# Where a LayerNorm's weight and bias are applied: in the norm that stores the rows, or in the pass that reads them

**Trace summary.** How to read it: one execution, slowest core, us unless ns; L and a number is a source line. 1 busy time by engine, 2 the same in 40 slices (tenths; PEclk the granted TensorE clock), 3 DMA queues, 4 the chain that set the end, 5 groups by cost and what they waited for, 6 DMA issues and landing times.

```text
span 2276.7 us, 30888 instructions; the slowest of 8 cores (2268.8 to 2276.7 us)
## 1 busy us (share of the span) xinstructions
PE 2195.9 (96%) x10900; PEld 1031.6 (45%) x10900; DVE 1316.8 (58%) x2025; ACT 582.8 (26%) x883; POOL 382.9 (17%) x448
## 2 busy tenths in 40 slices
PE   2989999999999999998999999999999999999997
PEld 1434444444444555554444444444444444444443
DVE  4316976767675776546678765545454545454524
ACT  4114111111111111145666671111111111111110
POOL 4003311111111110102443442101010101010101
PEclk8999999999999999999999999999999999999998
DMA  9994433433332434635975567312121212121300
GB/s 246 187 212 137 138 145 95 146 96 136 103 139 84 162 116 134 156 94 142 240 187 167 147 155 176 93 65 84 65 83 65 84 65 84 65 84 65 102 1 37
DMA packets 124823, 272.33 MB, mean 120 GB/s; under 512 B 10432, under 2 KB 58688, under 8 KB 124544
## 3 DMA queue, kind: packets, MB, share of 16 engines
q1 hardware_dynamic: 86640, 157.55, 23.7%
q0 software_dynamic: 29392, 97.79, 16.7%
q10 hardware_dynamic: 8640, 15.02, 1.8%
HBM read 232.04 MB, written 75.51 MB: 135 GB/s over the span
## 4 chain that ended last, share of the span: by engine, by line
PE 91%; DMA 3%; DVE 2%; issue 2%; ACT 1%; SPq 1%; POOL 0%; DVEq 0%; ACTq 0%; POOLq 0%
PE ps L314 53%; PE ps L321 25%; PE ps L408 4%; PE ps L339 3%; PE ps L348 3%; DMA t_hT<-scr_n 1%; DMA t_W<-adaT 1%; PE ps L377 1%; DVE t_stt L748 1%; PE ps L364 1%; PE ps L382 1%; PE ps L391 0%; SPq L1222 0%; DMA t_W<-wgu 0%; DVE t_xs L833 0%
## 5 line engine op out<-in xcount | busy, mean ns | idle before, releaser
L314 PE MATMUL ps<-t_hT,t_W 128*128 128x512 bf16 (+1 forms) x5968 | 1238.9, 370 | 8.1 <-ACT t_xs L702 6.5
L314 PEld LDWEIGHTS ps<-t_hT,t_W 128*128 128x128 bf16 x5968 | 583.8, 98 | 660.3 <-issue 15.6
L321 PE MATMUL ps<-t_W,t_aT 128*128 128x512 bf16 x2860 | 621.1, 379 | 2.9 <-DVE t_aT L744 2.9
L744 DVE TENSOR_TENSOR t_aT<-ps,t_sg 128x512 bf16<-128x512 f32 (+1 forms) x374 | 248.0, 664 | 568.0 <-ACT t_sg L535 567.9
L535 ACT ACTIVATE t_sg<-ps 128x512 bf16<-128x512 f32 (+1 forms) x374 | 216.1, 578 | 1281.4 <-PE ps L314 1226.1
L321 PEld LDWEIGHTS ps<-t_W,t_aT 128*128 128x128 bf16 x2860 | 279.7, 98 | 340.2 <-issue 4.6
L1055 POOL TENSOR_TENSOR t_rs<-t_rs,t_mhalf 128x1 f32<-128x1 f32 x187 | 162.3, 868 | 1402.8 <-DVE t_rs L755 1402.0
L748 DVE BATCH_NORM_STATS2 t_stt<-t_xs 128x6 f32<-128x512 f32 x366 | 234.4, 682 | 27.5 <-DMA t_xs<-x_c 9.6
L988 DVE TENSOR_TENSOR ps<-ps,t_gate 128x512 f32<-128x512 f32 x122 | 84.7, 695 | 185.5 <-PE ps L321 185.5
L541 ACT ACTIVATE t_hT<-t_hT,t_msc 128x512 bf16<-128x512 bf16 (+1 forms) x124 | 86.5, 779 | 160.7 <-DMA t_hT<-scr_n 160.7
L408 PE MATMUL ps<-t_W,t_aT 128*128 128x512 bf16 x512 | 115.7, 379 | 0.0
(11 more groups left out here) (125 smaller groups left out, 1061.0 us busy)
## 6 DMA issues: line engine op xcount, KB each, us to landing
t_xs<-scr_x SPq DMA_DIRECT2D x92, 512.0 KB, 4.4
scr_x<-t_xs POOLq DMA_DIRECT2D x65, 512.0 KB, 3.1
t_xs<-x_c SPq DMA_DIRECT2D x57, 512.0 KB, 4.7
t_xs<-adaT SPq DMA_DIRECT2D x48, 512.0 KB, 4.4
t_W<-wgu POOLq DMA_DIRECT2D x44, 512.0 KB, 11.7
out_c<-t_xs POOLq DMA_DIRECT2D x32, 512.0 KB, 3.0
scr_n<-t_xs ACTq DMA_DIRECT2D x53, 256.0 KB, 2.0
t_hT<-scr_n SPq DMA_DIRECT2D x52, 256.0 KB, 6.1
```

Of the source, the lines that this page charges most:

```text
L314: ins = e.matmul(ps[:, b + gu, 0:T], lhsT=W[:, o:o + 128], rhs=H[0][:, 0:T // 32, kc, :], start=(kc == 0), stop=(kc == 7))
L321: ins = e.matmul(ps[:, k, :], lhsT=aT[:, fc, b * 128:(b + 1) * 128], rhs=W[:, o:o + 512], start=(fc == 0), stop=(fc == NFC - 1))
L744: e.tensor_tensor(out=aT[:, fc, 0:T], in0=ps[:, b + 1, 0:T], in1=sgt[:, fc % 2, 0:T], op=ALU.mult).then_inc(*up("act", (f, t, fc)))
```

**Old kernel.**

| | us |
|---|---|
| time, median of 3 | 2341.96 (2276.84 to 2382.01) |
| time of the profiled execution | 2278.2 |
| its span, slowest core | 2276.7 |
| PE busy (share of the span) | 2195.9 (96%) |
| VectorE (DVE) busy | 1316.8 (58%) |
| ScalarE (ACT) busy | 582.8 (26%) |
| GpSimd (POOL) busy | 382.9 (17%) |
| chain that ended last | PE 91%, DMA 3%, DVE 2% |

**Computes.**

```python
ALPHA, LN_EPS = 2.0 ** 0.25, 1e-5                      # x: (4, 8192, 1024) float32
def _ln_stats(x):
    mu = jnp.mean(x, axis=-1, keepdims=True)
    var = jnp.mean(jnp.square(x - mu), axis=-1, keepdims=True)
    return (x - mu) * lax.rsqrt(var + LN_EPS)
def layer_norm(x, g, b):
    return _ln_stats(x) * g + b
def modulate(x, shift, scale):                          # shift, scale: (B, D), from c
    return _ln_stats(x) * (1.0 + scale[:, None, :]) + shift[:, None, :]
def swiglu(h, w_gate, w_up, w_down):                    # 1024 -> 2816 -> 1024
    return (jax.nn.silu(h @ w_gate) * (h @ w_up)) @ w_down
...
    h = modulate(x, sh1, sc1)
    y = swiglu(h, ffn1_w_gate[l], ffn1_w_up[l], ffn1_w_down[l])
    x = layer_norm(ALPHA * x + 0.5 * g1[:, None, :] * y, ln1_g[l], ln1_b[l])
    h = modulate(x, sh2, sc2)
    y = token_mix(h, w_in[l], attn_sinks[l], pool_w_mix[l], pool_scale[l], w_out[l])
    x = layer_norm(ALPHA * x + g2[:, None, :] * y, ln2_g[l], ln2_b[l])      # x2
    h = modulate(x, sh3, sc3)
    y = swiglu(h, ffn2_w_gate[l], ffn2_w_up[l], ffn2_w_down[l])
    x = layer_norm(ALPHA * x + 0.5 * g3[:, None, :] * y, ln3_g[l], ln3_b[l])
```

**Change tried.** The mixer's norm now stores only (x - mean) * rstd, made by one VectorE instruction (`mix_norm`) after GpSimd's root; ScalarE's scaling (`mix_scale`) and GpSimd's addition (in `mix_finish`) are gone. The weight in `crow` and the bias, which after the mixer stands in `nwide`, are applied where x2 is used: by `affine` on VectorE for rows (new step `r0`, and for the four early rows in the mixer), and by `res_step` on GpSimd for residuals, at the chunks that `res_steps` names. Row steps of the third pass move so that they hold three steps each; in its first tile the rows have buffers 0 to 3 and each residual is loaded after that row's store. The load of the third gate moves into the mixer, and the order of loads in the third pass changes.

```diff
--- before.py
+++ after.py
@@ -97,12 +97,20 @@
     tiles = TILES0 if f == 0 else TILES1
     if t + 1 == len(tiles) or (f == 0 and t == 1):
         return []
+    if f == 1:
+        j, ph = divmod(fc - 9, 3) if t == 0 else divmod(fc - 4, 4)
+        return [("r%d" % ph, tiles[t + 1][j])] if 0 <= j < len(tiles[t + 1]) and ph < 3 else []
     if t == 0:
-        late = {10: "10", 11: "20", 13: "11", 14: "21", 21: "12 13 22 23"} if f == 0 else {
-            12: "10", 13: "20", 14: "11", 15: "21", 18: "12", 19: "22", 20: "13", 21: "23"}
+        late = {10: "10", 11: "20", 13: "11", 14: "21", 21: "12 13 22 23"}
         return [("r" + s[0], tiles[1][int(s[1])]) for s in late.get(fc, "").split()]
     j, ph = divmod(fc - 5, 4)
     return [("r%d" % (ph + 1), tiles[t + 1][j])] if fc >= 5 and ph < 2 and j < len(tiles[t + 1]) else []
+
+
+def res_steps(t, at):
+
+    first = [(17, 18), (20, 21), ((0, 0), (0, 1)), ((1, 0), (1, 1))] if t == 0 else [(6, 7), (10, 11), (14, 15), ((0, 1), (1, 0))]
+    return [(ph, TILES1[t][b]) for b in range(4) for ph in range(2) if first[b][ph] == at]
 
 
 def chunk_steps(f, t, fc):
@@ -138,9 +146,9 @@
     return {-1: [("p5", 31), ("p6", 31)], 0: [("p1", 32), ("p2", 32)], 1: [("p3", 32), ("p4", 32)], 2: [("p5", 32), ("p6", 32)]}.get(n, [])
 
 
-def row_slot(j):
-
-    return 4 - j % 2
+def row_slot(j, f=0, t=0):
+
+    return j if (f, t) == (1, 0) else 4 - j % 2
 
 
 def row_ends(blks):
@@ -612,12 +620,6 @@
                 e.wait_ge(*at("logden", n))
                 e.activation(out=den, in_=den, func=AF.Exp, scale=-1.0).then_inc(*up("recip", n))
 
-            def mix_scale(n):
-                k, s = mix_slot(n), n % 4
-                e.wait_ge(*at("centre", ("mix", n)))
-                e.wait_ge(*at("root", ("mix", n)))
-                e.activation(out=xs[k][:], in_=xs[k][:], func=AF.Copy, scale=rs[:, s, 1:2]).then_inc(*up("scaled", n))
-
             def seam(b, h):
                 if (b, h) == (0, 0):
                     qk(-1, 4, 1)
@@ -674,7 +676,7 @@
                             e.wait_ge(*at("attn", 31))
                         silu(f, t, fc)
                         for blk in stores.get(fc, []):
-                            store_row(f, blk, row_slot(tiles[t + 1].index(blk)))
+                            store_row(f, blk, row_slot(tiles[t + 1].index(blk), f, t))
                         if f == 0 and t == 1:
                             j, ph = divmod(fc, 2)
                             if 0 < fc < 9 and ph == 0:
...
@@ -720,8 +722,6 @@
                         silu(1, 0, 2 * i)
                     if n + 1 < NOWN:
                         attend(n + 1)
-                    if n:
-                        mix_scale(n - 1)
                     for kind, j in pb:
                         values(4 * t + 5 + j) if kind == "v" else qk(t + 1, j)
                     if t == 7:
...
@@ -763,6 +762,12 @@
                     e.wait_ge(*at("flip", spare[-1]))
                 e.tensor_scalar(out=nrow[2], in0=x, scalar1=mv[:, s, 0:1], scalar2=rs[:, s, 1:2], op0=ALU.subtract,
                                 op1=ALU.mult).then_inc(*up("norm", tag))
+
+            def affine(x, shift, tag):
+
+                e.tensor_tensor(out=x, in0=x, in1=crow[:], op=ALU.mult).then_inc(*up("x2_g", tag))
+                e.wait_ge(*at("x2_g", tag))
+                e.tensor_tensor(out=x, in0=x, in1=shift, op=ALU.add).then_inc(*up("x2", tag))
 
             def flip(d, tag):
 
@@ -797,11 +802,16 @@
 
             def step(f, t, kind, blk):
 
-                if kind in ("r1", "r2"):
+                if kind[0] == "r":
                     j = (TILES0 if f == 0 else TILES1)[t + 1].index(blk)
-                    k, s, tag = row_slot(j), 4 + j, ("row", f, blk)
-                    if kind == "r1":
+                    k, s, tag = row_slot(j, f, t), 4 + j, ("row", f, blk)
+                    if kind == "r0":
                         e.wait_ge(*at(f"xld{k}", tag))
+                        if (t, j) == (0, 0):
+                            e.wait_ge(*at("nwide", "lnb1"))
+                        affine(xs[k][:], nwide, tag)
+                    elif kind == "r1":
+                        e.wait_ge(*(at(f"xld{k}", tag) if f == 0 else at("x2", tag)))
                         sums(xs[k][:], s, tag)
                         meanvar(s, LN_EPS, tag)
                     else:
@@ -901,10 +911,11 @@
                 sums(xs[mix_slot(n)][:], n % 4, ("mix", n))
                 meanvar(n % 4, EPS_POST, ("mix", n))
 
-            def mix_centre(n):
-                if n == 0:
-                    e.wait_ge(*at("c_ln"))
-                centre(xs[mix_slot(n)][:], n % 4, crow[:], ("mix", n))
+            def mix_norm(n):
+                k, s = mix_slot(n), n % 4
+                e.wait_ge(*at("root", ("mix", n)))
+                e.tensor_scalar(out=xs[k][:], in0=xs[k][:], scalar1=mv[:, s, 0:1], scalar2=rs[:, s, 1:2], op0=ALU.subtract,
+                                op1=ALU.mult).then_inc(*up("mixnorm", n))
 
             def mix_resid(n):
                 k, b = mix_slot(n), spot.get(("out", n), 0)
@@ -988,7 +999,7 @@
                             e.tensor_tensor(out=ps[:, k + h, :], in0=ps[:, k + h, :], in1=gate[:, h * 512:(h + 1) * 512],
                                             op=ALU.mult).then_inc(*up("gated", (f, t, b, h)))
                             if h == 1:
-                                e.wait_ge(*at(f"xld{b}", ("res", f, blks[b])))
+                                e.wait_ge(*(at(f"xld{b}", ("res", f, blks[b])) if f == 0 else at("res_x2", blks[b])))
                                 e.wait_ge(*at("gated", (f, t, b, 1)))
                                 e.tensor_tensor(out=xs[b][:], in0=pair(k), in1=xs[b][:], op=ALU.add).then_inc(*up("resid", (f, blks[b])))
                             if f == 0 and t == last0:
@@ -1015,7 +1026,7 @@
                             e.wait_ge(*at("act", (1, 0, 2 * i)))
                         denom(n + 1)
                     if n:
-                        mix_centre(n - 1)
+                        mix_norm(n - 1)
                     if n + 1 < NOWN:
                         attn(n + 1)
                     if t == 7:
@@ -1025,8 +1036,14 @@
                         step(0, last0, kind, blk)
                     if 8 <= n < 24:
                         j, ph = divmod(n - 8, 4)
-                        if ph == 2:
+                        if ph == 1:
                             e.wait_ge(*at(f"x2ld{j % 2}", j))
+                            if j == 0:
+                                e.wait_ge(*at("c_ln"))
+                                e.wait_ge(*at("gate", "lnb1"))
+                            affine(x2_v[j % 2], gate[:], ("row2", j))
+                        elif ph == 2:
+                            e.wait_ge(*at("x2", ("row2", j)))
                             sums(x2_v[j % 2], 4 + j, ("row2", j))
                             meanvar(4 + j, LN_EPS, ("row2", j))
                         elif ph == 3:
...
@@ -1087,13 +1104,20 @@
                     e.dma_start(out=scr_n[1][blk], in_=xs[2][:].bitcast(BF16)[:, 0:D] if blk == 32 else nrow[blk % 2]).then_inc(*up(
                         "nxt_last" if blk == 32 else f"nxt{blk % 2}", blk, 16))
 
+            def res_step(t, ph, blk):
+                x = xs[TILES1[t].index(blk)][:]
+                if ph == 0:
+                    e.wait_ge(*at(f"xld{TILES1[t].index(blk)}", ("res", 1, blk)))
+                    if blk == 0:
+                        e.wait_ge(*at("nwide", "lnb1"))
+                    e.tensor_tensor(out=x, in0=x, in1=crow[:], op=ALU.mult).then_inc(*up("res_g", blk))
+                else:
+                    e.wait_ge(*at("res_g", blk))
+                    e.tensor_tensor(out=x, in0=x, in1=nwide, op=ALU.add).then_inc(*up("res_x2", blk))
+
             def mix_finish(n):
                 k = mix_slot(n)
-                e.wait_ge(*at("scaled", n))
-                if n == 0:
-                    e.wait_ge(*at("gate", "lnb1"))
-                e.tensor_tensor(out=xs[k][:], in0=xs[k][:], in1=gate[:], op=ALU.add).then_inc(*up("shifted", n))
-                e.wait_ge(*at("shifted", n))
+                e.wait_ge(*at("mixnorm", n))
                 e.dma_start(out=scr_x2[n], in_=xs[k][:]).then_inc(*up(f"xst{k}", ("x2", n), 16))
 
             def cast_mix(n):
@@ -1145,6 +1169,8 @@
                             first_root(fc // 2, ("third", fc // 2))
                         for kind, blk in chunk_steps(f, t, fc):
                             step(f, t, kind, blk)
+                        for ph, blk in res_steps(t, fc) if f == 1 else []:
+                            res_step(t, ph, blk)
                         if f == 0 and t == last0 and fc == 6:
                             e.wait_ge(*at("gateup", (0, last0, 4)))
                             e.dma_start(out=page(0, 5), in_=w_in_d).then_inc(*up("w_in", None, 16))
@@ -1154,6 +1180,8 @@
                         for h in range(2):
```

(73 more changed lines are left out.)

**Effect.** New time over old: 0.9967, so close to no change.

| | before | after |
|---|---|---|
| time, median of the timed runs, us | 2341.96 | 2270.66 |
| lowest time, us | 2276.84 | 2268.54 |
| span of the profiled execution, slowest core, us | 2276.7 | 2267.0 |
| ratio after / before (95% interval) | | 0.9967 (0.9957 to 0.9978) |

The medians stand 71 us apart, but the timed executions of either kernel scatter upward by far more than the change is worth, and the ratio compares undisturbed ones alone: 0.33% of 2277 us is 7.5 us.

The account below looks back on a forecast made before the run. PE was taken to set the pace before and after; 4 us from the mixer and 0 from the third pass, off 2341.96, gave 2338 us. The range was to keep most of the earlier spread, 2276.84 to 2382.01 us.

Parts of the forecast that it names:

- The change makes hardly any difference: Whole kernel: 4 us off the median before of 2341.96 us, giving 2338 us.
- The third pass is free: Third pass: VectorE gains 68 us of work, GpSimd 150 us, neither near PE; 0 us booked.
- 4 us from the mixer: Whole mixer: 4 us of gain booked, against PE idle of 2.8 us in 100.
- Whose time it was: Mixer, VectorE: about 15 us back from the norm, some 5 from early rows' normalising, 10 paid for them; net 10 us.
- A norm that waits for GpSimd's root: Mixer: VectorE's new norm waits for GpSimd's root, which starts right behind the variance, with two masks between; no cost booked.
- The way to slower: Third pass: a tile's late last residual holds up VectorE, then PE, by 6 us in each of 8 tiles; about 2390 us.

**Why the prediction came out right in total, and where a step missed.**

**The cause.** The gain of about 7.7 us (0.33%) lies wholly in the mixer and comes from taking one ScalarE scaling and one GpSimd addition out of each block. With both put back, and all the rest of the change kept, the time was that of the kernel before (ratio 1.0007, 0.9996 to 1.0018), and the mixer's stretch rose from 325.4 to 335.8 us on core 1. Leaving only the addition out of the kernel before cut its 333.7 us to 328.4, and leaving out only the scaling cut it to 328.1 (326.4 to 328.2 on the eight cores). Each alone repairs more than half of the 5.9 us lost at the mixer's start; the scaling also holds 0.4 to 0.6 us at each of four tile borders.

**The change makes hardly any difference.** Forecast: 4 us faster, hardly any difference. Measured: 0.33% faster. The forecast time, 2338 us, was the median before less 4, and that median lay 65 us above the lowest time before, 2276.84. The 67 us between 2338 and the 2270.66 measured are almost all this scatter of the timed executions and not a work of the change.

**The third pass is free.** Right. The forecast gave VectorE 68 us and GpSimd 150 us more work there, and booked nothing for it because neither engine would come near PE. From the last output product of the mixer to the last down product it took 884.0 us before and 884.1 after on core 1, and 884.0 to 884.1 on all eight cores of all eight kernels. PE waited for nothing in it. That VectorE's normalising would slow down beside GpSimd was also right: from 0.80 to 1.68 us in the mean over the third pass, and the last step of the output norm from 1.28 to 1.84, which the forecast hadn't counted. VectorE stood at 62% from 1700 to 1900 us (forecast 59%) and GpSimd at 28% (forecast 28%), and every chunk of gate and up still came in time.

**4 us from the mixer.** Direction right, the term undersized: 7.7. It was booked against PE's idle time in a window in the middle of the mixer, 2.8 us in 100. The start wasn't looked at, and 5.9 us of core 1's 8.3 came from there: 1.5 us because VectorE's output norm of block 32 ran beside GpSimd's addition, 2.0 because GpSimd's root for that block stood behind the addition and its store (VectorE waited 3.21 us for it before, 0.89 after), 0.6 of wait for a copy out of PSUM, and 1.7 of clock, as eight matmuls behind these waits took 3.57 us instead of 1.89. The granted clock was 0.91 and 0.92 of full in the two windows of 20 us from 1060 us and 1.00 after the change, so the matmuls ran in part at the lower of the two levels, 1.2 GHz. The forecast had no term for the clock.

**Whose time it was.** The forecast named the dropped scaling and addition but gave them no price, and took the gain from VectorE time: 15 us from a shorter norm and 5 from the early rows, less 10 for their weight and bias. This step failed, and that the sign came right all the same was in part luck. The durations came as said (1275 to 804 ns, 2179 to 805 ns), but with a norm of 1276 ns put in place of the 804 ns one the stretch stayed at 325.5 to 325.7 us on the four cores where neither a row nor a root came late. When the addition was left out of the kernel before, the early rows' normalising took 804 ns there too, and no tile border moved. VectorE's chain in a block waits for ScalarE's reciprocal, so time saved ahead of that is idle time afterwards: 0.43 us of idle before the attention product became 0.90. What counted were the engines with the most room, ScalarE (65% busy) and GpSimd (43%), by where their instructions stood: the scaling ahead of the copies that free PSUM banks (with it put back alone the stretch rose by 3.4 us), and the addition, which the scaling pushed back onto block 32's output norm and ahead of its root: the output norm took 2.77 us before, 1.28 with the addition put back alone and 2.70 with both put back, and VectorE waited for the root 3.2, 1.1 and 3.2 us. Their shares, 1.5 and 2.0 us, are read from the trace alone: no kernel had one without the other.

**A norm that waits for GpSimd's root.** Forecast as harmless, since the root starts right behind the variance. It was on seven of eight cores, and not on core 3. In one block GpSimd had to wait 4.86 us for a store before a weight load ahead of the root in its list, VectorE's norm waited 3.59 us, and the step took 9.92 us instead of 9.09. The four kernels made from the one after by putting work back or lengthening the norm show the same on six of 32 cores, with steps of 10.1 to 13.1 us, and none of the 24 cores of the three kernels whose centring waits for no root does, though GpSimd waited no longer than 3.0 us on any of them. The forecast left out what else stands in GpSimd's list ahead of the root.

**The way to slower.** A late last residual was named, at 2390 us. Nothing of it showed; the third pass had no wait of PE at all.

VectorE's slowdowns fit the Trainium skill, SBUF — State Buffer, section "Who interferes with whom": a VectorE instruction with two SBUF inputs contends with a GpSimd instruction that reads SBUF, as does one in a two-port mode, and one with at most one SBUF input outside those modes doesn't. The traces agree, though they don't show in which mode an instruction ran: the scalar_tensor_tensor on two SBUF tiles went from 1.27 to 2.77 us and the two-scalar normalising from 0.80 to 2.18, while the addition of a PSUM pair to an SBUF row that ran into the same GpSimd instruction took 1.21 us.

**What to carry to other kernels.**

Where one engine is nearly always busy, find the few steps in which it isn't, and look at each by itself: a window from the middle of a stage missed most of this gain, which sat in two of 31 steps at its start. An engine at 40% or 65% can hold the path by the order of its list; what matters about an instruction is which buffer release, or which result for another engine, stands behind it, and on which other instruction it falls. An instruction that newly waits for another engine also takes over what that engine waits for. Work of a busy stage may go to a later one for nothing if the later one has slack on the engines that get it, even where the two engines slow each other.

**What the runs showed of the hardware that wasn't expected.**

- The clock can fall behind short waits, and not every time. With the addition put back PE waited 0.8 and 1.8 us at the mixer's start on cores 1 and 5 alike; core 1 was granted 0.91 of the clock in the 20 us from 1060 us and core 5 1.00, and the stretches were 327.4 and 325.7 us. So four cores of eight paid 1.7 us for the same waits that cost the others nothing more. Before the change, with waits of 0.85, 1.30, 0.37, 1.90 and 0.59 us on core 1, all eight cores showed a clock below 1.00 in one or both windows from 1060 us; after it, with waits of 0.85 and 1.6 us, none did.
- A slow spell ahead of a wait for another engine is mostly free: before the change, cores with sixteen matmuls at 3.8 to 4.0 us instead of 2.33 then waited 1.8 to 1.9 us instead of 2.55 to 2.60. One behind the last wait is paid in full, 1.7 us.
- Two instructions that cost 0.2 to 2.0 and 3.4 us alone cost 10.4 together, since one moves the other to where it does harm. Putting back one part at a time would have laid a third to a half of the effect to their account.
- Without such interference the steps of the mixer repeat to 0.01 us between kernels (9.09, 9.98 and 12.54 us in all eight), so that a change of 0.1 us in one block can be read from a single trace, where the timed runs resolve about 0.1% (2.3 us).
